# Stick-breaking weights from sigmoid products, row-split scores, a spread residual, and one-hot rows made a step earlier

### What is the reference?

```python
def stick_breaking_attention(q, k, v):
    # A[t,s] = sigmoid(z_ts) * prod_{s<j<t} (1 - sigmoid(z_tj)), s < t, z = q.k/sqrt(d)
    def block(i):                                    # 128 queries
        z = jnp.einsum('bhqd,bhkd->bhqk', qb, kf) * scale
        strict = s_pos[None, :] < t_pos[:, None]
        lomb = jnp.where(strict, jax.nn.log_sigmoid(-z), 0.0)
        suffix = lax.cumsum(lomb, axis=3, reverse=True) - lomb
        a = jnp.where(strict, jnp.exp(jax.nn.log_sigmoid(z) + suffix), 0.0)
        return jnp.einsum('bhqk,bhkd->bhqd', a, vf)

h = layer_norm(x, ln_in_g, ln_in_b)                  # (1, 512, 1024) float32
# mixer: one projection of h into q,k,v of 8 forgetting heads, q,k,v of 8 stick-breaking heads
# (64 wide each) and two gates of 1024 columns
merged = sigmoid(g_fox) * (y_fox @ w_up_fox) + sigmoid(g_sb) * (y_sb @ w_up_sb)
h = layer_norm(ALPHA * h + merged @ w_out, ln1_g, ln1_b)
# 32 experts in 4 groups, top 2 of one group per token, expert width 512:
#   (silu(x @ w1[e]) * (x @ w3[e])) @ w2[e], then the weighted sum and another layer norm
```

### What was edited?

Stick-breaking: ScalarE reads the scores from PSUM twice and writes sigmoid(-z) (`left`) and sigmoid(z) (`beta`) into buffers that alternate between query blocks, one block ahead. VectorE masks both on the diagonal tile, runs one multiplying scan over `left`, and multiplies `beta` by the shifted result. Before, VectorE copied the scores, ScalarE applied Abs, Exp and Ln, VectorE did max-and-add, mask, an adding scan, a subtraction and a mask, and ScalarE applied Exp. In these passes the gates' sigmoid is one instruction for each half. Scores: q is kept in one tile, and a head's matmul uses its own 64 rows of qT and kT. The first layer norm's gain and shift for the residual, made for all four tiles ahead of the passes before, are made one tile at the end of each FoX pass. One-hot rows: those for group g+2 are made at the end of group g, behind the copy of the gathered tokens.

```diff
-                for a in range(2):
-                    rows_ = slice(64 * a, 64 * a + 64)
-                    act.activation(qz[rows_, a, :], ps[rows_, 5, :], ACT.Copy, scale=SCALE).then_inc(q_sb, 1)
+                act.activation(qT[:], ps[:, 5, :], ACT.Copy, scale=SCALE).then_inc(q_sb, 1)
...
+            def gate_direct(it, c):
+                act.wait_ge(g_mm, 2 * it + c + 1)
+                act.activation(sg[:, bass.ds(2 * it + c, 1), :], ps[:, 5 + c:6 + c, :], ACT.Sigmoid).then_inc(g_exp, 1)
+            def break_sticks(j, it, u):
+                W = P * (TT - u)
+                for a in range(2):
+                    act.wait_ge(score, 8 * it + 2 * u + a + 1)
+                    if u >= 2:
+                        act.wait_ge(pt_mm, 8 * it + 2 * u + a - 3)
+                    act.activation(left[u % 2][:, a, 0:W], ps[:, a, 0:W], ACT.Sigmoid, scale=-1.0).then_inc(s_left, 1)
+                    act.activation(beta[u % 2][:, a, 0:W], ps[:, a, 0:W], ACT.Sigmoid).then_inc(s_beta, 1)
...
-                        for a in range(2):
-                            act.wait_ge(s_z, 8 * j + 2 * u + a + 1)
-                            act.activation(wa[:, a, 0:W], wb[:, a, 0:W], ACT.Abs).then_inc(s_abs, 1)
...
+                    if not fox and u < TT - 1:
+                        break_sticks(j, it, u + 1)
...
-            act.wait_ge(rows_used, 1)
             with act.Fori(0, PAIRS) as j:
                 attend(j, j, True, False)
             st.n += OWN[True] * PAIRS
+            act.preload_act_table(ACT.Sigmoid)
...
-            for t in range(TT):
-                a = st.mark(dve.tensor_tensor(h[:, t, :], xn[:, t, :], rows[:, 0, :], ALU.mult))
-            for t in range(TT):
-                st.wait(a - (TT - 1) + t)
-                ins = dve.tensor_tensor(h[:, t, :], h[:, t, :], rows[:, 1, :], ALU.add)
...
+            def residual(own, t):
+                row = h[:, bass.ds(t, 1), :].rearrange("p o d -> p (o d)")
+                own.done(dve.tensor_tensor(row, row, rows[:, 0, :], ALU.mult))
+                dve.tensor_tensor(row, row, rows[:, 1, :], ALU.add).then_inc(rows_used, 1)
...
+                        L, B = left[u % 2], beta[u % 2]
+                        marks, kept = [], []
                         for a in range(2):
-                            dve.wait_ge(score, 8 * it + 2 * u + a + 1)
-                            dve.tensor_copy(wb[:, a, 0:W], ps[:, a, 0:W]).then_inc(s_z, 1)
...
+                            dve.wait_ge(s_left, 8 * j + 2 * u + a + 1)
+                            marks.append(own.mark(dve.tensor_tensor(L[:, a, dg], L[:, a, dg], upto[:], ALU.max)))
+                            dve.wait_ge(s_beta, 8 * j + 2 * u + a + 1)
+                            kept.append(own.mark(dve.tensor_tensor(B[:, a, dg], B[:, a, dg], keep[:], ALU.mult)))
                         for a in range(2):
                             own.wait(marks[a])
+                            rev = L[:, a, 0:W][:, ::-1]
+                            marks[a] = own.mark(dve.tensor_tensor_scan(
+                                rev, rev, zero[:, :].to_broadcast([P, W]), 1.0, ALU.mult, ALU.add))
                         for a in range(2):
+                            own.wait(kept[a])
                             own.wait(marks[a])
+                            dve.tensor_tensor(B[:, a, 0:W - 1], B[:, a, 0:W - 1], L[:, a, 1:W],
+                                              ALU.mult).then_inc(s_prob, 1)
...
                     copy_k(it + 2)
+                    if fox:
+                        residual(own, j)
...
-                    if q == 0 and not (first or last):
-                        dve.wait_ge(ga_mm, g + 1)
-                        one_hot(own, g + 1)
...
                 if not last:
                     xg_copy(ga_mm, g + 2, slice(0, QB * CAP), xg_v)
+                    one_hot(own, g + 2)
...
-                        pe.matmul(ps[:, a, 0:W], qz[:, a, i * P:(i + 1) * P], kT[:, 0:W],
+                        own = slice(HD * a, HD * a + HD)
+                        pe.matmul(ps[:, a, 0:W], qT[own, i * P:(i + 1) * P], kT[own, 0:W],
                                   start=True, stop=True).then_inc(score, 1)
```

More of the change, by code:

```diff
@@ L115, in build @@
         wc = at("wc", r[2] + 8 * KB, [P, 2, S])
+        wide_, narrow_ = 2 * S * 4, 2 * 384 * 4
+        left = [at("left0", r[2], [P, 2, S]), at("left1", r[2] + wide_, [P, 2, 384])]
+        beta = [at("beta0", r[2] + wide_ + narrow_, [P, 2, S]), at("beta1", r[2] + 2 * wide_ + narrow_, [P, 2, 384])]
         negf = at("negf", r[2] + 12 * KB, [P, 2, S])
-        qz = at("qz", r[3], [P, 2, S])
+        qT = at("qT", r[3], [P, S])
         kT = at("kT", r[3] + 4 * KB, [P, S])
@@ L137, in build @@
         mg_lo = at("mg_lo", b1, [P, KT, S], F32R)
-        xn = at("xn", b1, [P, TT, D])
         parts = at("parts", b1 + 16 * KB, [P, 3, TT, D], BF16)
@@ L182, in build @@
         keep = sm("keep", [P, P])
-        smask = sm("smask", [P, P])
+        upto = sm("upto", [P, P])
         tri = sm("tri", [P, P], BF16)
@@ L253, in build @@
         consts = sem("consts")
-        qz_zero = sem("qz_zero")
         dve_s = sem("dve_s")
@@ L272, in build @@
         f_prob = sem("f_prob")
[L273 to L276, removed]
+        s_left = sem("s_left")
+        s_beta = sem("s_beta")
         s_prob = sem("s_prob")
@@ L390, in _ @@
             sp.dma_start(wupf[:], w_up_fox[0].rearrange("(k p) n -> p k n", p=P)).then_inc(wupf_in, 16)
-            sp.wait_ge(rows_used, 1)
-            sp.dma_start(rows[:, 0, :], ln1_g[0].partition_broadcast(P)).then_inc(rows_in[1], 16)
-            sp.dma_start(rows[:, 1, :], ln1_b[0].partition_broadcast(P)).then_inc(rows_in[1], 16)
             def refill(it, qkv, fox):
@@ L422, in _ @@
                 refill(it, SB_SHIFT - NFOX * P, False)
+            sp.wait_ge(rows_used, TT)
+            sp.dma_start(rows[:, 0, :], ln1_g[0].partition_broadcast(P)).then_inc(rows_in[1], 16)
+            sp.dma_start(rows[:, 1, :], ln1_b[0].partition_broadcast(P)).then_inc(rows_in[1], 16)
             fill_pieces(CUTS[1:])
@@ L509, in _ @@
             st.mark(pool.memset(keep[:], 1.0))
-            st.mark(pool.memset(smask[:], 0.0))
+            st.mark(pool.memset(upto[:], 1.0))
             a = st.mark(pool.memset(ones[:], 1.0))
@@ L519, in _ @@
                                pattern=[[-1, P]], channel_multiplier=1).then_inc(consts, 1)
-            pool.affine_select(out=smask[:], in_=smask[:], compare_op=ALU.is_gt, fill=-BIG, base=0,
-                               pattern=[[-1, P]], channel_multiplier=1).then_inc(consts, 1)
+            pool.affine_select(out=upto[:], in_=upto[:], compare_op=ALU.is_ge, fill=0.0, base=0,
+                               pattern=[[1, P]], channel_multiplier=-1).then_inc(consts, 1)
             pool.affine_select(out=tri[:], in_=tri[:], compare_op=ALU.is_gt, fill=0.0, base=0,
@@ L635, in copy_q @@
                 act.wait_ge(q_mm, n)
-                for a in range(2):
-                    rows_ = slice(64 * a, 64 * a + 64)
-                    act.activation(qz[rows_, a, :], ps[rows_, 5, :], ACT.Copy, scale=SCALE).then_inc(q_sb, 1)
-            act.wait_ge(qz_zero, 2)
+                act.activation(qT[:], ps[:, 5, :], ACT.Copy, scale=SCALE).then_inc(q_sb, 1)
             copy_q(1)
@@ L660, in gate_sigmoid @@
                 act.activation(sg[:, bass.ds(2 * it, 2), :], gexp[:], ACT.Exp, scale=-1.0).then_inc(g_ok, 1)
-            OWN = {True: 1, False: 8 + 1}
+            def gate_direct(it, c):
[9 more added lines that the diff above has]
+                    act.activation(beta[u % 2][:, a, 0:W], ps[:, a, 0:W], ACT.Sigmoid).then_inc(s_beta, 1)
+            OWN = {True: 1, False: 0}
             def attend(j, it, fox, last):
@@ L678, in attend @@
                                            accum_out=rs[:, 0, 2 * u + a:2 * u + a + 1]).then_inc(f_exp, 1)
-                    else:
-                        for a in range(2):
-                            act.wait_ge(s_z, 8 * j + 2 * u + a + 1)
-                            act.activation(wa[:, a, 0:W], wb[:, a, 0:W], ACT.Abs).then_inc(s_abs, 1)
[L683 to L694, removed]
-                    if u == 0:
-                        gate_exp(it, 0)
-                        gate_exp(it, 1)
+                    elif u == 0:
+                        break_sticks(j, it, 0)
+                    if u == 0:
+                        for c in range(2):
+                            if fox:
+                                gate_exp(it, c)
+                            else:
+                                gate_direct(it, c)
+                    if not fox and u < TT - 1:
+                        break_sticks(j, it, u + 1)
                     if u == 2:
-                        logs = gate_ln(own, it)
+                        if fox:
+                            logs = gate_ln(own, it)
                         if not last:
                             copy_vt(it + 2)
```

(48 more changed lines are left out.)

### Where does the old version spend its time?

One profiled execution on the slowest core, in us unless ns is written; L12 is line 12 of the kernel. 1 busy time (PEld: TensorE's weight loads), 2 busy tenths in 40 slices (PEclk: granted clock), 3 DMA queues, 4 the chain that ended last, 5 costly groups with the idle time before them and its releaser, 6 DMA issues.

```text
span 1037.9 us, 15143 instructions
## 1 busy us (share of the span) xinstructions
PE 921.2 (89%) x5750; PEld 607.9 (59%) x5750; DVE 388.5 (37%) x849; ACT 254.3 (25%) x495; POOL 191.6 (18%) x134
## 2 busy tenths in 40 slices
PE   2889999998989998699299899898989989899984
PEld 2567877876767655487266555555555555455432
DVE  7575545656555464955801201102020110201006
ACT  2424344465455443312110001001010100001012
POOL 5413233132131121707600000000000000000023
PEclk9999999999999998899699999899999989899997
DMA  8162234522233332202979989999999999999824
GB/s 225 33 212 81 62 100 136 178 71 61 61 121 121 118 126 81 82 6 110 413 296 379 398 364 431 414 420 431 426 429 429 428 427 429 428 410 429 344 75 179
DMA packets 71569, 258.57 MB, mean 249 GB/s; under 512 B 9592, under 2 KB 50568, under 8 KB 59120
## 3 DMA queue, kind: packets, MB, share of 16 engines
q1 hardware_dynamic: 66224, 248.71, 61.2%
q10 hardware_dynamic: 4032, 5.18, 1.4%
q0 software_dynamic: 1280, 4.23, 1.2%
HBM read 250.82 MB, written 15.68 MB: 257 GB/s over the span
## 4 chain that ended last, share of the span: by engine, by line
PE 76%; DVE 13%; issue 5%; ACT 3%; DMA 1%; SPq 1%; DVEq 0%; POOL 0%; ACTq 0%; POOLq 0%
PE ps L1477 22%; PE ps L1508 11%; PE ps L1446 10%; PE ps L1239 5%; PE ps L1240 5%; PE ps L1241 5%; PE ps L1267 3%; PE ps L1303 3%; PE ps L1275 2%; PE ps L1360 2%; PE ps L1361 2%; PE ps L1362 2%; PE ps L1286 1%; DVE sg L1013 1%; DVE mg_lo L1005 1%
## 5 line engine op out<-in xcount | busy, mean ns | idle before, releaser
L1477 PE MATMUL ps<-ring,xg 128*64 128x256 f32 x2048 | 237.5, 388 | 0.9 <-ACT xg L778 0.9
L1477 PEld LDWEIGHTS ps<-ring,xg 128*64 128x64 f32 x2048 | 143.6, 135 | 101.7 <-issue 17.7
L1164 DVE TENSOR_TENSOR hm<-silu,ps 128x256 f32<-128x256 f32 x32 | 13.5, 421 | 357.9 <-PE ps L1477 357.9
L1446 PE MATMUL ps<-oh,parts 128*128 128x256 bf16 (+2 forms) x960 | 107.3, 273 | 26.3 <-DVE oh L1126 26.3
L1446 PEld LDWEIGHTS ps<-oh,parts 128*128 128x128 bf16 x960 | 82.3, 107 | 49.9 <-DVE oh L1126 22.2
L585 POOL DMA_INDIRECT yg<-y_by_slot,destu x8 | 7.7, 956 | 496.5 <-SPq L490 494.4
L801 ACT ACTIVATE ysb<-ps 128x512 f32<-128x512 f32 x32 | 19.1, 597 | 279.6 <-PE ps L1508 279.6
L552 POOL TENSOR_TENSOR w_lo<-w_raw,w_hi 128x1024 fp32r<-128x1024 f32 x21 | 50.7, 2415 | 147.0 <-ACT w_hi L608 147.0
L1239 PE MATMUL ps<-hT_hi,w_lo 128*128 128x512 f32 x192 | 77.5, 403 | 0.0
L1241 PE MATMUL ps<-hT_hi,w_hi 128*128 128x512 f32 x192 | 75.5, 393 | 0.0
L1240 PE MATMUL ps<-hT_lo,w_hi 128*128 128x512 f32 x192 | 75.5, 393 | 0.0
(11 more groups left out here) (223 smaller groups left out, 1283.5 us busy)
## 6 DMA issues: line engine op xcount, KB each, us to landing
ring<-in_w_dram SPq DMA_DIRECT2D x80, 2048.0 KB, 12.0
w<-in_w_dram SPq DMA_DIRECT2D x16, 2048.0 KB, 12.8
w_raw<-in_w_in_dram SPq DMA_DIRECT2D x24, 512.0 KB, 3.7
g_raw<-in_w_in_dram SPq DMA_DIRECT2D x16, 512.0 KB, 3.9
wout<-in_w_out_dram SPq DMA_DIRECT2D x1, 4096.0 KB, 12.8
y_by_slot<-ysb ACTq DMA_DIRECT2D x64, 64.0 KB, 6.6
h<-in_x_dram SPq DMA_DIRECT2D x4, 512.0 KB, 5.2
negf<-forget_sums SPq DMA_DIRECT2D x8, 256.0 KB, 4.4
```

The source lines that it names most:

```text
L1446: mm = pe.matmul(ps[:, dk // 2, (dk % 2) * 256 + cols.start:(dk % 2) * 256 + cols.stop], parts[:, c, t, dk * P:(dk + 1) * P], oh[:, t, col ...
L1477: mm = pe.matmul(ps[64 * half:64 * half + 64, 4 + c, 0:256], xg[:, k, q * CAP:(q + 1) * CAP], cols[:, k, half], start=(k == 0), stop=(k == ...
```

### How fast was the old version?

| what | value |
|---|---|
| time, median of three | 1036.83 us |
| the profiled execution's own time | 1039.47 us |
| its span | 1037.9 us |
| TensorE matmul busy | 921.2 us (89%) |
| VectorE busy | 388.5 us (37%) |
| ScalarE busy | 254.3 us (25%) |
| TensorE's share of the chain that ended last | 76% |
| DMA moved | 258.57 MB, mean 249 GB/s |

### Did it help?

Change in run time: -4.2%.

The changed kernel took 995.6 us (median of four runs, 995.01 to 995.82) against 1037.87 us for the kernel before (median of four runs, 1036.27 to 1039.2): a ratio of 0.9584, 95% interval 0.9568 to 0.96. That is 42.3 us less.

What follows compares the result with a forecast made beforehand. TensorE was taken to bound both head stages, with stick-breaking adding waits, and the DMA rate to limit the experts' gain. Sum: 1037 - 18 (chain) - 17 (row split) - 4 (residual) - 14 (experts) = 984 us, 966 to 1003 in 8 of 10 cases.

Steps and rivals of the forecast that it cites:

- the row split: Score matmuls: two heads on 64 rows each run side by side, about half of 44.6 us; about 17 us saved after overlap.
- the experts: Expert groups: one-hot wait removed offers 33 us; TensorE uses up its weight lead in two or three groups; only 14 us.
- the residual: Front of the first pass: residual leaves it and goes into VectorE's idle time; 4 us saved.
- the chain: Stick-breaking passes: new chain fits behind interleaved projections; three passes fall to some 39 us, 15 us, the fourth 3 us.
- The fourth pass: Fourth stick-breaking pass, whose neighbours are up-projections: the new chain saves 3 us.

### Why was the prediction right, and where it was off?

The forecast was 984 us (966 to 1003); measured were 995.6 us. The direction and the places were right. Of its four sizes the row split and the experts were too large, by 6.8 and 3.0 us, the residual was 1.2 us too small, and the chain fitted; the sum forecast was 53 us, the profiled executions differ by 44.4 us and the medians by 42.3.

**Main cause of the outcome.** 33.5 of the 44.4 us by which the span fell lie ahead of the first expert (its matmuls start at 486.5 us for 520.0 us), and 21.1 us of them in three stick-breaking passes: 42.7, 45.5 and 44.0 us before, 37.0 us each after. There TensorE had waited for a chain of copy, Abs, Exp, Ln, max-and-add, scan, subtraction and Exp, and lost clock behind the waits: 10.8 us of waits for ScalarE's last Exp and its copy of probT over the three passes, neither left after, and mean granted clocks of 0.99, 0.94 and 0.96, for 1.00 after. With that chain and the spread residual changed alone the kernel took 1012.22 us, 25.0 us less (26.8 by the profiled executions, 4.0 of them in the experts, which were left as they were), and the three passes took 38.3 us each. In the whole change the experts gave 11.0 us more, limited by the weights.

**The chain: 18 us forecast, about right.** The step was that the new chain fits behind the projections, so that a stick-breaking pass costs what a FoX pass costs. Measured with the chain changed and the scores left: 38.33, 38.33 and 38.25 us for a FoX pass of 38.2, 17.2 us in three passes where 15 had been forecast. The fourth pass was forecast at 3 us; from its start to the first expert the whole saving was only 1.1 us with the chain alone. That pass had been busy on TensorE for all of 39.74 us, so no wait was there to take away; the 3 us rested on no row.

**The row split: 17 us forecast, 10.2 measured.** The step was that about half the busy time of the score records (44.6 us), less what two records overlap, is time saved, in all eight passes. The busy time did fall by what was forecast and more, 44.6 to 25.9 us. But a busy time counts records to their modelled ends, and these overlap what comes next. From start to start, two blocks of 256 columns and what follows, before:

```profile
159.24 1.13 PE L1267 MATMUL ps<-kT,qz 128*128 128x256 f32 x4
160.21 0.82 PE L1275 MATMUL ps<-ident,wc 128*128 128x128 f32 x6
```

and after:

```profile
150.85 0.70 PE L1258 MATMUL ps<-kT,qT 64*128 64x256 f32 x4
151.48 0.88 PE L1267 MATMUL ps<-ident,wc 128*128 128x128 f32 x6
```

the busy time falls by 0.43 us and the time to the next instruction from 0.97 to 0.63 us, by 0.34. Over the four blocks a FoX pass fell by 1.27 us (38.2 to 36.95), where the records say 2.03 (1.98, 1.45, 1.13 and 0.71 to 1.13, 0.92, 0.70 and 0.49). What is missing is overlap with the instructions behind: at 512 columns the weight load for the next full-row matmul started 0.59 us ahead of the end of the pair's records before (139.13 for 139.72), and 0.07 us ahead after (131.33 for 131.40). The second matmul behind that pair starts 2.06 us after it before and 1.40 us after, 0.66 us less where the records say 0.85. That both heads ran side by side is shown by the shorter records and starts: with two tiles of 64 rows, 1.98 / 1.13 = 1.75 times by records at 512 columns, and 0.97 / 0.63 = 1.54 times by starts at 256 columns. The Trainium skill, page "TensorE: Matmul & The Clock Gate", section "Measured speedup vs the span model", gives 3.07 times for four row tiles of 32 rows at 512 columns; no run here has four tiles. Beside the other parts the split was worth 1.27 us in each of seven passes, about 9 us, and some 1.2 us in the last stretch (2.3 us against the 1.1 us of the chain alone). Applied alone to the kernel before, it gave 16.2 us. By stages 4.0 us of the gain lie in the experts, which it doesn't touch, and 4.0 us beyond three times 1.27 in the stick-breaking passes: mostly time at low clock behind the old chain's waits (mean clocks of 1.00, 0.96 and 1.00 for 0.99, 0.94 and 0.96; the waits stayed, 10.5 for 10.8 us), which the new chain removes anyway. The three stick-breaking passes gained 7.8 us by the split alone, 17.2 us by the chain alone and 21.1 us by both.

**The residual: 4 us forecast, 5.2 measured.** The step was that taking it from the front of the first pass gives 4 us and that it costs nothing in VectorE's idle time. Before, its eight instructions held VectorE for 9.2 us at the front of the first FoX pass, and TensorE had one long wait for VectorE in that pass, and a mean clock of 0.96:

```profile
PE ps L1275 <- DVE wc L943: 3.4, 1, 3.4
```

With the chain and residual changed this wait is gone, the clock is 1.00, and the pass fell by 5.2 us (43.3 to 38.1); the other FoX passes stayed at 38.2 us, so VectorE's idle time did absorb it. The residual was not changed alone; that the chain has no part in this is read from its place in the stick-breaking passes.

**The experts: 14 us forecast, 11.0 measured.** The step was that six groups offer some 33 us (by the forecast's own 61.3 and 56 us a group it is 32, and 363.7 us less six times 55.2 is 32.5), but that TensorE would use up its lead over the weights in two or three groups and then run at their pace. This is what the trace shows: three groups at 55.2 to 55.4 us, then three at 60.1 to 60.3 us, and 17.4 us of waits for the ring, the place of w1 and w3. With the one-hot rows made a step earlier and nothing else changed the kernel took 1027.25 us, 9.9 us less; with half of each w2, the experts' last weights, left out of the changed kernel from the second group on it took 974.96 us, 20.6 us less than with all of it, and all six groups took 55.2 us. What the sum lacked is the last group. The six groups before it gained 17.3 us (363.7 to 346.4), but from the last group's issue to the final sum it now takes 53.6 us (902.03 to 955.58) for 47.3 (952.75 to 1000.02): the lead that had been spent was missing there, 6.3 us, of which 5.2 are waits of TensorE for the weights. With half of each w2 left out that stretch took 47.3 us again.

**Why the parts don't add up.** Measured alone they gave 9.9, 16.2 and 25.0 us, 51.1 together, and together 42.3. By the profiled executions the three gave 54.6 us and all together 44.4, 10.2 us apart. Of these the stick-breaking passes hold 3.9 us (7.8 + 17.2 - 21.1) and the experts 7.6 us (10.5 + 4.0 + 4.0 - 11.0); the other stages, with 1.3 us, go the other way. In the experts the two kernels that left them untouched ran 4 us faster than the profiled execution of before, by clock behind the one-hot wait, and the one-hot move removes that wait.

### What carries over to other kernels?

Price a shorter matmul by the distance between starts, up to where the stream behind it runs evenly again, not by the busy time of its records, and only in passes where the engine is the limit. Where an engine is to be freed of a wait, divide the bytes of a period by the measured rate first: here 25.2 MB in twelve loads and 0.6 MB of stores at the 428 to 429 GB/s seen before the change are 60.2 us, and 60.1 to 60.3 us came, so a period of 55.2 us could last only until the lead of the loads was gone, and the lead has to be paid for once more at the end. Two repairs of one loss, here of the time at low clock behind the old chain's waits, are worth less together than apart. And before a stage's gain is booked to an edit, look whether the edit touches it: 4.0 us in the experts came with two edits that don't.

### What did the runs show of the hardware?

A DMA share near 1 doesn't by itself say that a stage is bound by its transfers. With half of each w2 left out the share was still 0.99 to 1.00, at 391 to 393 GB/s, and TensorE waited for no weights; with all bytes it was 1.01 at 428 to 429 GB/s. The waits of the consumer (none, and 17.4 us) and the landing time told the two apart: a load of 2 MB took a median of 12.0 us before, 21.8 us after, and 9.8 us in the experts with half of each w2 left out. The Trainium skill, page "DMA: Bandwidth & Descriptors", section "Measured (HBM→SBUF, 128 partitions, SWDGE, issued from GpSimd)", has 425 GB/s for one 16 MB transfer issued from GpSimd, with the other core of the pair idle. The 428 to 429 GB/s here, with loads of 2 MB issued by SyncE one behind the other, agree within 1%.

The clock behind one and the same wait isn't fixed: after 3.23 us of waiting, twelve gather records took 1.49 us at a granted clock of 1.00 in one group and 2.74 us at 0.50 to 0.52 in others, and two kernels with identical experts differed by 4 us in that stage for it.

The residual's second instruction took 3.31 us in each FoX pass and the first 1.22 us, for the same shape; ahead of the passes both had taken 1.22 us. It ran beside GpSimd's subtractions of weights:

```profile
166.99 1.22 DVE L903 TENSOR_TENSOR h<-h,rows 128x1024 f32 x1
...
167.36 3.10 POOL L551 TENSOR_TENSOR g_lo<-g_raw,g_hi 128x1024 fp32r<-128x1024 f32 x1 [4.02 <-ACT g_hi L607]
168.24 3.31 DVE L904 TENSOR_TENSOR h<-h,rows 128x1024 f32 x1
...
170.42 3.38 POOL L551 TENSOR_TENSOR w_lo<-w_raw,w_hi 128x1024 fp32r<-128x1024 f32 x1
```

GpSimd's first instruction was longer too, 3.10 us where its kind averaged 2.38 us before. The starts read as if the two engines took turns: the product, begun before GpSimd's instruction, kept its length though they ran side by side for 0.85 us, and the sum, begun during it, ended 1.09 us behind its end (171.55 for 170.46 us). The Trainium skill, page "GPSIMD Engine Reference", section "1. Specifications", says that GpSimd's SBUF interfaces are shared with VectorE where VectorE reads two inputs from SBUF. The trace fits that, though GpSimd's times in a profile are rough, and no run here separated the two engines. It cost TensorE nothing: with it the FoX passes took 38.2 us as before.
